# Hybrid decoder step on eight cores: one VectorE step and four 1 MB transfers change their place beside the q units

## The chip, the cores and the metric

The kernel runs on one Trainium2 chip, as one program on its 8 NeuronCores (cores 0 to 3 are one die, 4 to 7 the other). The metric is the device time in microseconds (us) of the slowest core. The cores do not talk to each other.

## The reference

One layer of a hybrid decoder. One input projection of the residual stream (1024 prompt tokens, and 8 sample streams of 4 tokens) feeds three head groups: an RG-LRU with a causal convolution and a linear recurrence, a Mamba-2 scan (SSD) with its own convolution, and a cross-attention into 256 memory tokens with 4 heads of 256. Their outputs are gated, mixed by one output projection, added to the residual and normalized. The part around the change is the attention, the memory's K and V (which are outputs too), and the decay of the scan:

```python
mk = (memf @ w_mem_k[l].astype(f32)).reshape(bp, N_MEM, MEM_HEADS, MEM_HEAD_DIM)
mv = (memf @ w_mem_v[l].astype(f32)).reshape(bp, N_MEM, MEM_HEADS, MEM_HEAD_DIM)
...
s = jnp.einsum('blhd,bmhd->bhlm', q, mem_k.astype(f32)) * (MEM_HEAD_DIM ** -0.5)
pr = jax.nn.softmax(s, axis=-1)
o = jnp.einsum('bhlm,bmhd->blhd', pr, mem_v.astype(f32)).reshape(bsz, seqlen, D_XA)
xa_out = o * jax.nn.silu(xa_gate)
...
acum = jnp.cumsum(da, axis=2)
```

For the prompt, `mem_k` and `mem_v` are the `mk` and `mv` just computed. For the samples they are the cached keys and values of the inputs.

## The kernel before, in words

**Tiling.** Each core owns 128 prompt tokens and one sample stream of 4 tokens (132 columns, `OT`). The recurrences need all earlier tokens, so each core also projects the whole window of 1024 + 4 columns for the channels of the two recurrences. Everything is laid out channels on partitions, tokens on columns.

**The weight stream.** All large weights come as 92 units of 128x1024 floats (512 KB), in the order in which TensorE uses them, through six slots of the buffer `wraw` (`SLOTS`, 6). SP sends them with `load_unit` (L385): the load of unit n waits until TensorE has used unit n-6 (`unit_used`), and then it is issued at L388. All transfers of the kernel, stores too, are issued by SP one after the other, on one queue of 16 DMA engines. An SP instruction that waits holds back all that is behind it.

**The order of the work.** `make_schedule` (L74) writes out one list of steps by hand. TensorE, ScalarE and VectorE each walk through that list, and each does its own part of every step. Ahead of the change's place it has 8 units K (keys of the memory), 8 units V (values, in two banks; the last unit, V7, completes `("V", 4, 1)`), and DT (the time step of the scan, L565). Then come 8 units Q (q of the own tokens, L511), 8 units XG (the attention's gate, L511), and between the XG units the attention: AS (scores, L575), BS (scores of the samples against the cached keys `ck`, L584), AT and BPT (transposes), AO (output with `vm`, L607), BO (output of the samples with the cached values `cv`, L616), BOT. Behind that P0 begins, the first unit of the scan's projection (L493 to L495), with DTT (L653) behind its first third.

**VectorE there.** Each Q step copies its bank to `q` (L1051). The steps DTA, DTB, DTC, DTH and DTF compute the time step and the decay on 16 partitions. DTF (L1130 to L1137) makes a mask with three memsets, runs the decay's running sum over 1028 columns (L1133) and makes three small copies of it, which DTG (L1141) reads later. AS reduces the scores (L1001) and makes `b_q` (L1061), with which BS begins. XGS multiplies a gate with its tanh (L1008) and so sets the bank free.

**ScalarE there.** It takes units apart into a high part, three units ahead of the step it is at (`hi_units`, L771; `AHEAD` is 3). At XG5 this is P0, and the instruction waits until P0's weights have landed; the tanh of the gates (L823) and the copies out of banks (L778) stand behind it in its queue.

**Transfers around the change.** Cached keys (`ck`, 1 MB) go out behind the load of Q3, cached values (`cv`, 1 MB) behind that of Q6, the store of K (`kT`, 1 MB) behind that of XG1, and the store of V (`vm`, 1 MB) behind that of XG4; six small loads (L422) stand behind XG2. The first one has a wait for V7 ahead of it, and each store has one for the copy of its last bank out of PSUM.

Of the kernel before, what the change touches and what calls it, by code (L numbers as in the profile page):

```python
# [37 lines left out]
Q = SEQ // CORES  # L38
# [35 lines left out]
def make_schedule():  # L74

    s = [("K", t) for t in range(NT)] + [("V", t) for t in range(NT)] + [("DT", 0)]
    for t, chain in enumerate(("DTA", "DTB", "DTC", "DTH", "DTF")):
        s += [("Q", t), (chain, 0)]
    s += [("Q", 5), ("Q", 6), ("Q", 7), ("XG", 0), ("AS", 0), ("XG", 1), ("XGS", 0), ("AS", 1), ("XG", 2), ("XGS", 1), ("BS", 0),
          ("XG", 3), ("XGS", 2), ("AT", 0), ("XG", 4), ("XGS", 3), ("AT", 1), ("BPT", 0), ("DTG", 0), ("XG", 5), ("AO", 0),
          ("XGS", 4), ("DTD", 0), ("XG", 6), ("BO", 0), ("XGS", 5), ("XG", 7), ("XGS", 6), ("DTE", 0), ("XGS", 7), ("AO", 1),  # L90
          ("BOT", 0), ("MIXA", 0)]

    def thirds(name, i):
        return [(name, i), (name + "M", i), (name + "L", i), (name + "X", i)]
    s += [("P", 0), ("DTT", 0)] + thirds("P", 0)[1:] + [("C", 0), ("C", 1), ("OX", 0), ("OX", 1), ("CV", 0)]
    s += thirds("P", 1)[:3] + [("CS", 0), ("S", 0), ("PX", 1), ("OX", 2), ("OX", 3), ("BT", 0), ("OX", 4), ("CV", 1)]
    s += thirds("P", 2)[:3] + [("S", 1), ("PX", 2), ("BT", 1), ("CB", 0), ("SMP", 0), ("EA", 0), ("OX", 5), ("BC", 0), ("EA", 1),
                               ("EA", 2), ("CV", 2), ("OX", 6), ("OX", 7)]

    for t in range(NT + 1):  # L100
        first, middle, end, copy = thirds("P", 3 + t) if t < NT - 1 else thirds("R", t - NT + 1)
        s += [first] + ([("ST", t - 1)] if t else []) + [middle] + ([("S", 2 + t)] if t < NT else [])
        s += [("ZS", t - 1)] if t else []
        s += [end] + ([("YO", t - 1)] if t else []) + ([("Z", t), ("XT", t)] if t < NT else []) + [copy]
        s += [("SQ", t - 1)] if t else []
        s += [] if t < NT else [("RMS", 1), ("GT", 0), ("G", 1), ("GU", 0), ("GS", 0), ("GV", 0)]
        s += [("BC", t + 1)] if t < 3 else [("RMS", 0)] if t == 4 else [("G", 0)] if t == 7 else []
        s += [("CV", 3 + t) if t < NT - 1 else ("RCV", t - NT + 1)]
    s += [("FA", 0)]
    for i in range(2, NT):  # L110
        first, middle, end, copy = thirds("R", i)
        s += [first, middle, ("FB", i - 2), end, ("GS", i - 1), copy, ("RCV", i), ("GT", i - 1), ("G", i),
              ("GU", i - 1)]
        s += [("OS", i - 2)] if i == 2 else []
        s += [("GV", i - 1), ("FA", i - 1), ("OR", i - 2)]
    s += [("FB", 6), ("GS", 7), ("GT", 7), ("OS", 1), ("GU", 7), ("OS", 2), ("GV", 7), ("OS", 3), ("FA", 7), ("OR", 6), ("FB", 7),
          ("OS", 4), ("OS", 5), ("OS", 6), ("OS", 7), ("OR", 7), ("LN", 0)]
    return s


SCHEDULE = make_schedule()
WINDOW = dict(P=0, PM=1, PL=2, R=0, RM=1, RL=2)
GATE_PARTS = dict(GT=0, GU=1, GV=2)
# [68 lines left out]
def hybrid_step(nc, A, O):  # L192
    with ExitStack() as top:
# [127 lines left out]
        def filled(*key):  # L321

            k, n = TURN[key]
            return ready[k], n + 1

        def emptied(*key):

            k, n = TURN[key]
            return read[k], n + 1
# [54 lines left out]
        def _(sp):  # L384
# [16 lines left out]
            def store(dst, src):  # L401
                sp.dma_start(dst, src).then_inc(stored, 16)
# [5 lines left out]
            for n in range(1, UNITS):  # L408
                load_unit(n)
                kind, i = ORDER[n]  # L410
# [8 lines left out]
                if kind == "XG" and i == 2:  # L419
                    for dst, src in ((r_state[:], A["rg_state"]), (r_h0[:], A["rg_h0"]), (c_state[:], A["ssd_state"]),  # L420
                                     (chan[:], A["chan_par"]), (lnp[:], A["ln"]), (keep[:], A["c_keep"])):
                        sp.dma_start(dst, src).then_inc(late_in, 16)  # L422
                if kind == "Q" and i == 3:
                    sp.wait_ge(*filled("V", 4, 1))
                    sp.dma_start(ck[:], A["cache_k"]).then_inc(ck_in, 16)
                if kind == "Q" and i == 6:
                    sp.dma_start(cv[:], A["cache_v"]).then_inc(cv_in, 16)
                if kind == "XG" and i == 1:
                    sp.wait_ge(*emptied("K", NT - 1, 0))
                    store(O["mem_kT"], kT[:])  # L430
                if kind == "XG" and i == 4:
                    sp.wait_ge(*emptied("V", 4, 1))
                    store(O["mem_v"], vm[:])
                if kind == "P" and i == 2:
# [1052 lines left out]
```

## Time and profile before

| what | value |
|---|---|
| median of 3 runs | 505.29 us |
| lowest, highest | 500.17, 505.44 us |
| the profiled execution's own time | 503.31 us |
| its span (slowest core, first to last instruction) | 501.5 us, core 4 |
| spans of the 8 cores | 496.1 to 501.5 us |
| TensorE busy (matmul) | 467.3 us, 93% |
| VectorE, ScalarE, GpSimd busy | 299.7, 191.3, 82.2 us |
| DMA | 62.29 MB, 124 GB/s over the span |

The profile is one execution, and the page is that of its slowest core. Times within it count from that core's first instruction. The execution's own time is 1.8 us longer than the longest span (503.31 less 501.5). A wait in square brackets behind an instruction is the idle time of its engine ahead of it, and who ended it.

### The profile page before, as it was taken

What the parts mean: (1) busy time and instruction counts of PE and PEld (TensorE: products, weight loads), DVE (VectorE), ACT (ScalarE), POOL (GpSimd) and SP (SyncE); (2) the same over time, 40 slices, a digit from 0 to 9 for tenths busy, and PEclk for the clock granted to TensorE, in tenths of its full rate; (3) what the DMA queues carried; (4) which work ended last, traced back from release to release, by engine and by line L of the source; (5) the groups of instructions that cost most, each with busy time, mean ns of one, the idle gap of its engine ahead of it and who ended that gap; (6) DMA issues with size and microseconds to landing.
All of it is one profiled execution on the core that took longest, in us unless ns stands there. A gap on an engine that the chain in (4) does not pass through costs nothing.

```text
span 501.5 us, 7777 instructions; the slowest of 8 cores (496.1 to 501.5 us)
## 1 busy us (share of the span) xinstructions
PE 467.3 (93%) x3156; PEld 434.1 (87%) x3156; DVE 299.7 (60%) x557; ACT 191.3 (38%) x314; POOL 82.2 (16%) x48
## 2 busy tenths in 40 slices
PE   2899998989999999999999999979999999997883
PEld 2897798879999999999999999968898898896782
DVE  3348537644554877856855964646955855856463
ACT  4565441331033222212122112037566566567512
POOL 1256100010110720220220300022022022000000
PEclk9999999999999999999999999989999999999787
DMA  8999589970732321121121110263245045044201
GB/s 215 309 321 322 181 244 282 300 241 4 264 135 88 128 85 41 44 85 41 45 86 42 43 43 1 84 172 94 75 105 137 18 120 136 10 129 162 74 20 43
DMA packets 19691, 62.29 MB, mean 124 GB/s; under 512 B 3656, under 2 KB 5064, under 8 KB 19144
## 3 DMA queue, kind: packets, MB, share of 16 engines
q1 hardware_dynamic: 19656, 61.80, 40.3%
q8 instruction: 25, 0.41, 0.3%
q14 instruction: 10, 0.08, 0.1%
HBM read 58.04 MB, written 3.76 MB: 123 GB/s over the span
## 4 chain that ended last, share of the span: by engine, by line
PE 79%; DMA 7%; DVE 5%; ACT 5%; issue 2%; POOL 1%; SPq 1%; ACTq 0%
PE bank L493 16%; PE bank L495 15%; PE bank L494 15%; PE bank L511 13%; DMA wraw<-in_w_stream 7%; PE bank L747 5%; PE bank L716 2%; PE bank L640 2%; PE bank L565 1%; PE bank L706 1%; ACT r_tva L932 1%; PE bank L730 1%; POOL wlo L476 1%; PE bank L755 1%; ACT whi L771 1%
## 5 line engine op out<-in xcount | busy, mean ns | idle before, releaser
L493 PE MATMUL bank<-xs,whi 128*128 128x344 f32 (+1 forms) x432 | 140.5, 325 | 0.2 <-ACT r_tva L932 0.2
L494 PE MATMUL bank<-xs,whi 128*128 128x344 f32 (+1 forms) x432 | 137.7, 319 | 0.0
L495 PE MATMUL bank<-xs,wlo 128*128 128x344 f32 (+1 forms) x432 | 137.4, 318 | 0.0
L476 POOL TENSOR_TENSOR wlo<-wraw,whi 128x1024 fp32r<-128x1024 f32 x26 | 64.4, 2480 | 137.1 <-ACT whi L771 136.0
L493 PEld LDWEIGHTS bank<-xs,whi 128*128 128x128 f32 x432 | 81.2, 188 | 2.6 <-issue 1.5
L495 PEld LDWEIGHTS bank<-xs,wlo 128*128 128x128 f32 x432 | 81.2, 188 | 0.0
L494 PEld LDWEIGHTS bank<-xs,whi 128*128 128x128 f32 x432 | 81.1, 188 | 0.0
L511 PEld LDWEIGHTS bank<-xo,wraw 128*128 128x128 f32 x544 | 64.9, 192 | 3.3 <-issue 1.3
L511 PE MATMUL bank<-xo,wraw 128*128 128x132 f32 (+1 forms) x544 | 67.2, 280 | 0.3 <-DMA wraw<-in_w_stream 0.3
L474 POOL CAST whi<-wraw 128x1024 fp32r<-128x1024 f32 x14 | 16.5, 1176 | 207.3 <-DMA wraw<-in_w_stream 207.3
L790 ACT ACTIVATE xpad<-bank 128x344 f32<-128x344 f32 x36 | 16.5, 459 | 87.7 <-PE bank L495 87.5
L1015 DVE SCALAR_TENSOR_TENSOR cy<-xpad,c_par,cy 128x1031 f32<-128x1031 f32 x30 | 43.5, 1449 | 1.1
L747 PE MATMUL bank<-cy,w_rg 128*128 128x344 f32 (+1 forms) x96 | 36.0, 489 | 5.5 <-ACT r_tva L932 5.3
L932 ACT ACTIVATE r_tva<-bank,r_der 128x344 f32<-128x344 f32 (+1 forms) x48 | 25.7, 548 | 25.9 <-PE bank L747 25.1
L1015 DVE SCALAR_TENSOR_TENSOR cy<-xpad,r_par,cy 128x1031 f32<-128x1031 f32 x24 | 31.0, 1293 | 0.8
L747 PEld LDWEIGHTS bank<-cy,w_rg 128*128 128x128 f32 x96 | 16.9, 198 | 16.1 <-issue 9.3
L493 PE MATMUL bank<-m_h,whi 128*128 128x256 f32 x64 | 19.4, 303 | 10.5 <-DVE wlo L975 10.5
L771 ACT ACTIVATE whi<-wraw 128x1024 fp32r<-128x1024 f32 x20 | 21.0, 1055 | 19.3 <-DMA wraw<-in_w_stream 19.3
L1316 DVE TENSOR_TENSOR yt<-EA,bank 128x132 f32<-128x132 f32 x8 | 2.3, 292 | 39.1 <-PE bank L731 39.1
L792 ACT ACTIVATE xpad<-bank 128x336 f32<-128x336 f32 x18 | 8.1, 452 | 42.0 <-PE bank L495 42.0
L1350 DVE TENSOR_TENSOR r_tva<-r_tva,r_sq 128x1031 f32<-128x1031 f32 x8 | 13.2, 1650 | 18.2 <-ACT r_sq L951 18.2
L493 PEld LDWEIGHTS bank<-m_h,whi 128*128 128x128 f32 x64 | 13.1, 204 | 10.9 <-DVE wlo L975 10.9
(265 smaller groups left out, 725.2 us busy)
## 6 DMA issues: line engine op xcount, KB each, us to landing
wraw<-in_w_stream SPq DMA_DIRECT2D x92, 512.0 KB, 5.8
x_raw<-in_xT SPq DMA_DIRECT2D x8, 514.0 KB, 10.9
m_raw<-in_memT SPq DMA_DIRECT2D x4, 256.0 KB, 7.0
ck<-in_cache_k SPq DMA_DIRECT2D x1, 1024.0 KB, 6.0
cv<-in_cache_v SPq DMA_DIRECT2D x1, 1024.0 KB, 7.7
out_mem_kT<-kT SPq DMA_DIRECT2D x1, 1024.0 KB, 12.9
out_mem_v<-vm SPq DMA_DIRECT2D x1, 1024.0 KB, 14.3
w_rg<-in_w_rg SPq DMA_DIRECT2D x8, 128.0 KB, 2.5
```

Of the source, the lines that this page charges most:

```text
L474: nc.gpsimd.tensor_copy(hi, wraw[:, n % SLOTS, :]).then_inc(pool_hi, 1)
L476: nc.gpsimd.tensor_tensor(lo, wraw[:, n % SLOTS, :], hi.bitcast(F32), ALU.subtract).then_inc(lo_pool, 1)
L493: mm(out, lh, rh, start=first, stop=False, skip_group_check=skip)
L494: mm(out, lh, rl, start=False, stop=False, skip_group_check=skip)
L495: return mm(out, ll, rh, start=False, stop=last, skip_group_check=skip)
L511: last = mm(out[:, 0:w], wraw[:, n % SLOTS, k * P:(k + 1) * P], src[:, k, cols], start=k == 0, stop=k == NT - 1)
L747: give(mm(o[:, 0:c1 - c0], w_rg[:, i % 2, p, :], cy[:, i % 2, c0:c1], start=True, stop=True), kind, i, p)
L771: fn(hi_of(n), wraw[:, n % SLOTS, :], ACT.Copy).then_inc(hi_done, 1)
L790: fn(dst[:, K1 + c0:K1 + c1], bank[:, k, 0:c1 - c0], ACT.Copy).then_inc(read[k], 1)
L932: fn(r_tva[i % 2][:, p, c0:c1], bank[:, k, 0:c1 - c0], ACT.Tanh, scale=0.5, bias=r_der[:, 1 + p, i:i + 1]).then_inc(read[k], 1)
L1015: ins = stt(o, src[:, first - K1 + k:last - K1 + k], w[:, k:k + 1], o, ALU.mult, ALU.add)
L1350: tt(r_v[:, cols], r_v[:, cols], r_sq[:, cols], ALU.mult).then_inc(rg_b, 1)
```

## The change

In the hand-written list DTF moves from behind Q4 to behind Q7. On SP, the two loads `ck` and `cv` and the two stores of K and V all stand behind the load of Q5, in that order and with the waits that they had. The load of Q4 and of Q5 now stands ahead of them. Nothing else is changed: every instruction is still there, with the same banks.

```diff
@@ -83,9 +83,9 @@
     s = [("K", t) for t in range(NT)] + [("V", t) for t in range(NT)] + [("DT", 0)]
-    for t, chain in enumerate(("DTA", "DTB", "DTC", "DTH", "DTF")):
+    for t, chain in enumerate(("DTA", "DTB", "DTC", "DTH")):
         s += [("Q", t), (chain, 0)]
-    s += [("Q", 5), ("Q", 6), ("Q", 7), ("XG", 0), ("AS", 0), ("XG", 1), ("XGS", 0), ("AS", 1), ("XG", 2), ("XGS", 1), ("BS", 0),
+    s += [("Q", 4), ("Q", 5), ("Q", 6), ("Q", 7), ("DTF", 0), ("XG", 0), ("AS", 0), ("XG", 1), ("XGS", 0), ("AS", 1), ("XG", 2), ("XGS", 1), ("BS", 0),
@@ -420,15 +420,12 @@
-                if kind == "Q" and i == 3:
+                if kind == "Q" and i == 5:
                     sp.wait_ge(*filled("V", 4, 1))
                     sp.dma_start(ck[:], A["cache_k"]).then_inc(ck_in, 16)
-                if kind == "Q" and i == 6:
                     sp.dma_start(cv[:], A["cache_v"]).then_inc(cv_in, 16)
-                if kind == "XG" and i == 1:
                     sp.wait_ge(*emptied("K", NT - 1, 0))
                     store(O["mem_kT"], kT[:])
-                if kind == "XG" and i == 4:
                     sp.wait_ge(*emptied("V", 4, 1))
                     store(O["mem_v"], vm[:])
```

On SP's queue of before, from the last loads ahead of V7's end to the unit behind the V store. The loads of `wraw` are in order Q2 and Q3 (the first row), Q4, Q5, Q6, Q7, XG0, XG1, XG2, XG3, XG4 and XG5; `v_unit` and `bank_readyN` are semaphores that TensorE raises, `bank_readN` are raised when a bank has been read.

```order
L388 DMA wraw<-in_w_stream 128x1024 [waits v_unit] x2
L425 DMA ck<-in_cache_k 128x2048 [waits bank_ready2]
L388 DMA wraw<-in_w_stream 128x1024 [waits v_unit]
L388 DMA wraw<-in_w_stream 128x1024 [waits bank_ready2]
L388 DMA wraw<-in_w_stream 128x1024 [waits bank_ready5]
L427 DMA cv<-in_cache_v 128x2048
L388 DMA wraw<-in_w_stream 128x1024 [waits bank_ready6]
L388 DMA wraw<-in_w_stream 128x1024 [waits bank_ready7]
L388 DMA wraw<-in_w_stream 128x1024 [waits bank_ready0]
L402 DMA out_mem_kT<-kT 128x2048 [waits bank_read6]
```

The same place now. The loads of `wraw` are Q2, Q3 and Q4 (first row), Q5, and behind the four large transfers Q6, Q7, XG0, XG1.

```order
L388 DMA wraw<-in_w_stream 128x1024 [waits v_unit] x3
L388 DMA wraw<-in_w_stream 128x1024 [waits bank_ready2]
L425 DMA ck<-in_cache_k 128x2048 [waits bank_ready2]
L426 DMA cv<-in_cache_v 128x2048
L402 DMA out_mem_kT<-kT 128x2048 [waits bank_read6]
L402 DMA out_mem_v<-vm 128x2048 [waits bank_read2]
L388 DMA wraw<-in_w_stream 128x1024 [waits bank_ready5]
L388 DMA wraw<-in_w_stream 128x1024 [waits bank_ready6]
L388 DMA wraw<-in_w_stream 128x1024 [waits bank_ready7]
L388 DMA wraw<-in_w_stream 128x1024 [waits bank_ready0]
```

Q4's load no longer stands behind the wait for V7 and behind `ck`. Q5's load stands ahead of `ck`, and the 4 MB of `ck`, `cv`, K and V are all ahead of the load of Q6. The two stores no longer stand among the XG units.

On VectorE before, from the copy of Q4 to the first softmax (AS0):

```order
L1051 COPY q<-bank 128x132
L1130 MEMSET d_lo 16x1028
L1131 MEMSET d_lo 16x8
L1132 MEMSET d_lo 16x1
L1133 SCALAR_TENSOR_TENSOR d_cum<-d_lo,d_hi 16x1028
L1135 COPY d_ac<-d_cum 16x132
L1136 COPY d_last<-d_cum 16x8
L1137 COPY d_last<-d_cum 16x1
L1051 COPY q<-bank 128x132 x3
L1001 TENSOR_REDUCE a_mx<-bank 128x2
L1002 TENSOR_SCALAR a_mx<-a_mx 128x2
```

The same stretch of VectorE now (line numbers are three lower in the changed kernel):

```order
L1048 COPY q<-bank 128x132 x4
L1127 MEMSET d_lo 16x1028
L1128 MEMSET d_lo 16x8
L1129 MEMSET d_lo 16x1
L1130 SCALAR_TENSOR_TENSOR d_cum<-d_lo,d_hi 16x1028
L1132 COPY d_ac<-d_cum 16x132
L1133 COPY d_last<-d_cum 16x8
L1134 COPY d_last<-d_cum 16x1
L998 TENSOR_REDUCE a_mx<-bank 128x2
L999 TENSOR_SCALAR a_mx<-a_mx 128x2
```

The copies of Q5, Q6 and Q7 are now ahead of the seven instructions of DTF, and the first of them that is late is the reduction of AS0. TensorE's, ScalarE's and GpSimd's own instructions stand in the same order as before.

## Rows read from the trace of the kernel before

**Rows 1.** Cores of the execution: span and mean granted clock of TensorE
```profile
core 0: 501.3 us, clock 0.979
core 4: 501.5 us, clock 0.979
```
**Rows 2.** Chain of waits that ended last: shares of the span by engine
```profile
PE 79%; DMA 7%; DVE 5%; ACT 5%; issue 2%; POOL 1%; SPq 1%; ACTq 0%
```
**Rows 3.** Timeline of TensorE, core 4: start, length, line, operation, count, idle before
```profile
60.08 7.60 PE L565 MATMUL bank<-xs,d_ws 128*48 128x344 f32 x48
67.52 16.36 PE L511 MATMUL bank<-xo,wraw 128*128 128x132 f32 x144
85.37 1.97 PE L575 MATMUL bank<-kT,q 128*128 128x256 f32 x8 [1.49 <-DVE q L1051]
...
98.84 2.07 PE L511 MATMUL bank<-xo,wraw 128*128 128x132 f32 x16 [0.27 <-DMA wraw<-in_w_stream]
...
106.83 1.09 PE L616 MATMUL bank<-cv,b_pt 128*32 128x256 f32 x16 [2.34 <-DVE xgate L1008]
...
115.63 0.74 PE L653 MATMUL bank<-ident,d_ts 48*128 48x48 f32 x9
```
**Rows 4.** Chain of waits in order of time, core 4
```profile
92.69 12.52 DMA wraw<-in_w_stream
...
106.28 0.18 ACT xgate L823
```
**Rows 5.** Timeline of ScalarE, core 4
```profile
105.23 1.06 ACT L771 ACTIVATE whi<-wraw 128x1024 fp32r<-128x1024 f32 x1 [5.97 <-DMA wraw<-in_w_stream]
```
**Rows 6.** Timeline of VectorE, core 4
```profile
80.84 0.92 DVE L1130 MEMSET d_lo<- 16x1028 f32 x1 [0.16 <-issue]
...
84.48 0.13 DVE L1137 COPY d_last<-d_cum 16x1 f32<-16x1 f32 x1
84.54 0.68 DVE L1051 COPY q<-bank 128x132 f32<-128x132 f32 x3
87.37 0.69 DVE L1001 TENSOR_REDUCE a_mx<-bank 128x2 f32<-128x512 f32 x1 [2.15 <-PE bank L575]
```
**Rows 7.** Timeline of SP's issues, core 4
```profile
60.27 0.33 SPq L425 DMA_DIRECT2D ck<-in_cache_k  x1
60.64 9.20 SPq L388 DMA_DIRECT2D wraw<-in_w_stream  x3
...
83.53 1.01 SPq L402 DMA_DIRECT2D out_mem_v<-vm  x1
```
**Rows 8.** DMA issues, core 4: count, KB each, us from issue to landing
```profile
ck<-in_cache_k SPq DMA_DIRECT2D x1, 1024.0 KB, 6.0
...
out_mem_kT<-kT SPq DMA_DIRECT2D x1, 1024.0 KB, 12.9
out_mem_v<-vm SPq DMA_DIRECT2D x1, 1024.0 KB, 14.3
```
**Rows 9.** Windows, core 4: length, busy us by engine, then granted clock, DMA share, GB/s
```profile
20.00:40.00 20.00, 19.77 (x152) 18.93 (x152) 9.16 (x7) 12.19 (x18) 11.48 (x5) 1.00 0.99 316
80.00:105.00 25.00, 22.74 (x189) 21.05 (x187) 14.10 (x45) 4.76 (x17) 0.00 (x0) 1.00 0.99 299
85.00:90.00 5.00, 4.63 (x29) 4.36 (x30) 1.79 (x7) 1.19 (x5) 0.00 (x0) 1.00 0.91 229
90.00:95.00 5.00, 5.00 (x48) 4.23 (x48) 2.86 (x9) 1.66 (x8) 0.00 (x0) 1.00 1.01 381
```
**Rows 10.** Timeline of TensorE, core 0
```profile
85.37 1.97 PE L575 MATMUL bank<-kT,q 128*128 128x256 f32 x8 [1.24 <-DVE q L1051]
...
112.78 0.74 PE L653 MATMUL bank<-ident,d_ts 48*128 48x48 f32 x9
...
331.96 0.81 PE L738 MATMUL bank<-EA,mean_w 128*128 128x132 f32 x2 [3.70 <-ACT EA L914]
```
**Rows 11.** Window of core 0 (columns as in rows 9)
```profile
330.00:340.00 10.00, 7.81 (x28) 5.97 (x29) 3.73 (x8) 5.45 (x9) 1.21 (x1) 0.66 0.22 90
```

## Prediction

> **What bounds the kernel now.** I read the list of cores first. The slowest is core 4 with 501.5 us, but core 0 ends 0.2 us before it, both at a mean clock of 0.979 [rows 1]. So a gain counts only if both have it. Next the shares of the chain of waits: TensorE carries 79% of it and DMA 7% [rows 2]. The kernel is bound by TensorE's instructions, which the change leaves alone. What can be had is its idle time in this place. Third, TensorE's timeline there [rows 3]: it waits three times between V7's end at 60.1 us and DTT at 115.63. It waits 1.49 us ahead of AS0 for VectorE's copy of Q7, 0.27 us ahead of XG5 for its unit, and 2.34 us ahead of BO for a gate's bank.
>
> The first wait's cause stands in VectorE's timeline [rows 6]. DTF runs from 80.84 to 84.61 us (84.48 and 0.13), and the copies of Q5, Q6 and Q7 come behind it in one piece. TensorE had Q7 and XG0 done at 83.88 (67.52 and 16.36, nine units of 1.82 us). The third wait looks like VectorE's, but the chain in order of time shows another cause [rows 4]: P0's load goes out at 92.69 and takes 12.52 us. ScalarE stands idle for 5.97 us for it [rows 5], with the tanh of XG4 behind it, and only then can VectorE empty the bank that BO writes. So the 2.34 us are a wait for DMA, passed on over two engines. The unit is late because the queue is full: from 80 to 105 us the DMA share is 0.99 at 299 GB/s [rows 9], while the two stores take 12.9 and 14.3 us to land [rows 8].
>
> Last, a core of the other die [rows 10]. Core 0 starts AS0 at 85.37, like core 4, after a wait of 1.24 us. It reaches DTT at 112.78, core 4 at 115.63: it has none of the DMA waits (2.85 us less). Nevertheless it ends as late. At 331.96 it waits 3.70 us, and in the 10 us from 330 its clock is 0.66 [rows 11]. That mean of 1.2 and 2.4 GHz (0.5 and 1.0) puts 6.8 of 10 us at the lower level, where half the work is lost: 3.4 us. Part of each core's end is thus decided there.
>
> **The change, part by part.**
>
> DTF behind Q7: no instruction is added or taken. The copies of Q5 to Q7 come without delay, and TensorE's wait ahead of AS0 goes: minus 1.49 us on core 4, minus 1.24 on core 0. DTF itself lasts 3.77 us. Q7 ends at 82.06 (67.52 and eight times 1.82), its copy at about 82.3, so DTF ends at about 86.1. Late next is the reduction of AS0: TensorE has AS0 ready 1.8 us after 83.88, at 85.7, and the reduction begins at about 86.1 where it began at 87.37 [rows 6]. That is earlier than before and no wait for TensorE, as AS1 and three XG units lie between it and the first transpose. DTG, which reads DTF's results, is far behind. Cost nothing; without TensorE's XG0 and AS0 as cover it would cost the 3.77 us.
>
> The four transfers beside Q5: `ck` went at 60.27, directly ahead of the loads of Q4 and Q5 [rows 7]. Now Q4 goes before V7 ends, as soon as V6 has been used, and Q5 at 60.1. Then SP issues the four in about 2.5 us (0.33 to 1.01 each in [rows 7]), a time at which its next duty is Q6's load at 69.3, when Q0 has been used. No duty of SP is late. The V store's wait for ScalarE's copy lasts less than 1 us and holds back nothing but itself.
>
> What is late is data. Now 4.19 MB stand ahead of Q6's load in the queue, with Q5's unit and its own 5.24 MB from 60.2 us on. TensorE wants Q6 at 67.52 and six times 1.82, at 78.4 us. `ck` alone, on a queue that was nearly empty, took 6.0 us [rows 8]; 1.05 MB at 316 GB/s are 3.3, so 2.7 us lie around a transfer. Q6 then lands at 62.9 plus 5.24 MB over the rate, and the rate is the unknown. The rows bound it: 381 GB/s gives 76.7 (no wait), 316 gives 79.5, 299 gives 80.4, 229 gives 85.8, a wait of 7.4 us [rows 9]. I take 316, the stretch in which the queue was always full and of which the load stream is most like this one, and so a wait of 1.1 us. It is the same for all cores, as all do this at the same time. Behind Q6 a unit takes 1.66 us at that rate, less than TensorE's 1.82, so there is no second wait.
>
> The Trainium skill (DMA: Bandwidth & Descriptors, section on queues, rings and completion order) says that each DMA engine consumes the descriptors of a ring in order. That speaks against this change: Q6 cannot pass the 4 MB. The 12.52 us of P0's load in a full queue [rows 4] agree. Without that rule Q6 would be there after about 5 us and the wait of 1.1 us would be nothing.
>
> The stores gone from among the XG units: the queue loses 2.1 MB of the stretch from 75 to 98 us and 1.05 MB of `cv` ahead of Q7. P0 would be sent at about 92.3 and land by about 98 (79.5, ten units of 1.66, and 2, my guess, for the six small loads), ahead of 99.3, when ScalarE asks for it (105.23 less 5.97). So the waits of 0.27 and 2.34 us go: minus 2.61 us on core 4, nothing on core 0, which has none. Late next behind P0's load is nothing that I can find: from DTT on TensorE works without a gap until it reaches the recurrences' gates.
>
> **The sum.** Core 4: minus 1.49, 0.27 and 2.34, plus 1.1, is minus 3.0 us, a span of 498.5. Core 0: minus 1.24, plus 1.1, is minus 0.1, and its span stays at 501.2 us. Core 0 is then the slowest. The execution lies 1.8 us over the span (503.31 less 501.5), so the time is 503.0 us, 0.3 us less than the profiled one. The median of the three runs, 505.29, is 2.0 us over the profiled execution, and the lowest, 500.17, is 3.1 us under it; 503.0 lies between them and I leave it there.
>
> **The rivals.**
>
> *Q6 is in time.* The rate is as high as in the best 5 us, 381 GB/s. For it: fewer bytes are left for the other stretches, and single cores without waits exist. Against it: no stretch of 10 us or more in the rows has it. Then core 0 gains 1.24 and core 4 4.1 us: 501.3 less 1.24 plus 1.8 gives 501.9 us.
>
> The Trainium skill (HBM Reference, specifications) gives two cores of a pair about 358 GB/s each when both stream. By that figure, an estimate, Q6 would land at 77.5 and not be waited for. The trace has 316 where all eight stream [rows 9], so the measured rate decides.
>
> *Slower: Q6's wait drops the clock.* Writes and reads of all cores fall together, and the rate is that of 85 to 90 us, 229 GB/s, or little better. Its place is TensorE ahead of Q6. The point from which it decides is a wait of some 3.7 us, as core 0's, after which the clock was 0.66 for 10 us [rows 10, 11]; that needs 5.24 MB in 19.2 us, 273 GB/s or less. Its price is at least 3.7 and 3.4 us. Core 0: 501.3 less 1.24 plus 7.1, plus 1.8, gives 509.0 us. For it: 229 is a measured rate for a stretch with a store in it. Against it: that stretch also held six small loads, and the mean over 25 us is 299.
>
> *Nothing arrives at the end.* The gain moves TensorE against its wait ahead of the recurrences, where cores of the same lead end differently: core 0 loses there the 2.85 us it was ahead of core 4. What is gained before could be lost there: 503.3 us, as the profiled execution. This is also what remains if the change does what it says and the wait for Q6 eats all of it.
>
> **How the numbers follow.** The forecast 0.50, nothing arrives 0.18, Q6 in time 0.20, slower 0.12. The likeliest is 503.0 us. Shares of it: one per cent is about 5 us, and that is about what a measurement of this kernel can tell from no change, since three runs of it lie 5.3 us apart. Of the first three cases nearly all lies within 1%; some of Q6 in time, and a share of the scatter, is faster by more: 0.11. Slower by more are the slower case and a little of the scatter: 0.10. Within 1%: 0.79. The range goes from the gain case less 2 us of scatter, 499.7, to 507.0, between the median plus its scatter and the slower case's 509.0.
>
> **What would show it.** In the profile of the changed kernel: no wait of TensorE ahead of AS0 (L572 there); the reduction of AS0 right behind DTF; a wait of about 1 us for the unit at Q6, over 3.5 us in the slower rival, none in the other; no wait of ScalarE for P0 and none of TensorE ahead of BO; the V store landed by about 78 us. From AS0 to DTT core 4 should take 27.4 us as core 0 does now, where it took 30.3. I am wrong if Q6 lands after 82 us, if later units are waited for too, or if the cores' ends differ from before by more than their leads at DTT, which would make the clock the cause.

## The result, and the profile after

The changed kernel takes 507.18 us (median of 20 runs, lowest 505.21), the kernel before 505.37 us beside it (20 runs, lowest 500.17). The ratio is 1.0048, with a 95% interval of 1.0029 to 1.0067: slower by half a per cent, where a faster 503.0 us was forecast, and 0.2 us above the range's end of 507.0. Three of the 20 executions of each kernel were 5 to 11% longer, with a die at a lower clock, and the ratio compares the means of the other 17 (504.5 and 506.8 us). The profiled execution took 505.85 us, 2.5 us more than that of before.

The cores of it (four of eight), to be set beside [rows 1]:

```profile
core 0: 503.9 us, clock 0.983
...
core 2: 496.4 us, clock 0.986
...
core 4: 504.1 us, clock 0.979
...
core 7: 498.1 us, clock 0.983
```

Core 4 and core 0, the two slowest of before, are 2.6 us longer each. The shares of the chain of waits that ended last, engine by engine:

```profile
PE 81%; DMA 7%; ACT 4%; DVE 3%; issue 1%; SPq 1%; POOL 1%; ACTq 0%
```

VectorE's share has gone from 5% to 3%, TensorE's has grown by as much [rows 2]. Where that is shows TensorE's timeline on core 4, which answers to [rows 3]; lines are three lower now:

```profile
60.16 7.60 PE L562 MATMUL bank<-xs,d_ws 128*48 128x344 f32 x48
67.60 10.96 PE L508 MATMUL bank<-xo,wraw 128*128 128x132 f32 x96
83.07 7.33 PE L508 MATMUL bank<-xo,wraw 128*128 128x132 f32 x48 [4.51 <-DMA wraw<-in_w_stream]
90.24 1.89 PE L572 MATMUL bank<-kT,q 128*128 128x256 f32 x8
...
108.69 1.09 PE L613 MATMUL bank<-cv,b_pt 128*32 128x256 f32 x16
...
117.50 0.74 PE L650 MATMUL bank<-ident,d_ts 48*128 48x48 f32 x9
```

All three waits of before are gone: nothing stands ahead of AS0 (L572), of XG5, or of BO (L613). In their place stands one wait of 4.51 us ahead of Q6, after 96 matmuls (Q0 to Q5). And a second loss has no bracket: the 48 matmuls of Q6, Q7 and XG0 take 7.33 us. In the same kernel core 7 waits 1.40 us there and does the same 48 in 5.67:

```profile
79.03 5.67 PE L508 MATMUL bank<-xo,wraw 128*128 128x132 f32 x48 [1.40 <-DMA wraw<-in_w_stream]
```

On core 4 that is 1.66 us more, and the clock is where they went. The windows show it (columns as in [rows 9]: the last three are granted clock, DMA share and GB/s):

```profile
60.00:65.00 5.00, 5.00 (x34) 3.83 (x33) 0.00 (x0) 1.58 (x3) 0.00 (x0) 1.00 0.88 225
65.00:70.00 5.00, 5.00 (x40) 4.49 (x39) 0.40 (x2) 1.96 (x4) 0.00 (x0) 1.00 0.89 272
70.00:75.00 5.00, 5.00 (x47) 5.00 (x46) 3.40 (x6) 2.67 (x4) 0.00 (x0) 1.00 1.05 362
75.00:80.00 5.00, 3.56 (x32) 3.36 (x30) 4.04 (x5) 2.21 (x3) 0.00 (x0) 1.00 0.98 225
80.00:85.00 5.00, 1.93 (x11) 1.93 (x12) 0.96 (x3) 0.00 (x0) 0.00 (x0) 0.87 1.00 325
85.00:90.00 5.00, 5.00 (x37) 5.00 (x36) 1.51 (x3) 0.00 (x0) 0.00 (x0) 0.78 0.87 249
```

Before, TensorE worked through 85 to 95 us at 1.00 [rows 9]. Now the mean of the two levels, 1.2 and 2.4 GHz, is 0.87 and 0.78 over the ten microseconds that hold the wait's end and what follows it. The last column shows the other half: with a share of 0.87 to 1.05 the queue moves 225 to 362 GB/s, and 225 also in a stretch with a share of 0.98.

The transfers, from SP's timeline and the DMA issues of core 4, which answer to [rows 7, 8]:

```profile
60.73 0.43 SPq L425 DMA_DIRECT2D ck<-in_cache_k  x1
61.20 0.43 SPq L426 DMA_DIRECT2D cv<-in_cache_v  x1
61.67 0.47 SPq L402 DMA_DIRECT2D out_mem_kT<-kT  x1
62.19 1.31 SPq L402 DMA_DIRECT2D out_mem_v<-vm  x1
69.59 7.53 SPq L388 DMA_DIRECT2D wraw<-in_w_stream  x5
```

```profile
ck<-in_cache_k SPq DMA_DIRECT2D x1, 1024.0 KB, 10.1
...
out_mem_v<-vm SPq DMA_DIRECT2D x1, 1024.0 KB, 19.8
```

```profile
wraw<-in_w_stream SPq DMA_DIRECT2D x1, 512.0 KB, 13.4
```

The last row is that of the window around 69.59, Q6's load alone. It lands at 83.0 us (69.59 and 13.4), where 79.5 was forecast. By the prediction's own formula, from 60.2 us on and with 2.7 us around a transfer, 5.24 MB took 20.1 us: 261 GB/s, not 316. SP was in time for everything: the four were issued in 2.8 us, and the next duty came at 69.59.

ScalarE's instruction on P0, for [rows 5], has no idle time ahead of it any more:

```profile
103.94 1.06 ACT L768 ACTIVATE whi<-wraw 128x1024 fp32r<-128x1024 f32 x1
```

VectorE's timeline, for [rows 6], has DTF behind the last copy of a q unit and the reduction of AS0 right behind DTF:

```profile
88.64 0.30 DVE L1048 COPY q<-bank 128x132 f32<-128x132 f32 x1 [1.97 <-PE bank L508]
89.08 0.92 DVE L1127 MEMSET d_lo<- 16x1028 f32 x1
...
92.73 0.13 DVE L1134 COPY d_last<-d_cum 16x1 f32<-16x1 f32 x1
92.79 0.67 DVE L998 TENSOR_REDUCE a_mx<-bank 128x2 f32<-128x512 f32 x1
```

The reduction (92.79) begins 2.55 us after TensorE has begun AS0 (92.79 less 90.24), and TensorE waits for none of it.

Over all cores, the time from DT's first matmul to DTT's first (on core 4 after: 117.50 less 60.16, 57.34 us) is a good measure of this place. It has a floor of 50.9 us, found below on cores without any wait in it.

| core | wait ahead of Q6, us | DT to DTT after | before |
|---|---|---|---|
| 0 | 4.02 | 56.87 | 52.70 |
| 1 | 2.69, and 1.41 ahead of Q7 | 55.54 | 52.65 |
| 2 | 1.53 | 52.76 | 52.62 |
| 3 | 4.28 | 57.12 | 52.62 |
| 4 | 4.51 | 57.34 | 55.55 |
| 5 | 4.55 | 57.90 | 56.79 |
| 6 | 3.45 | 57.62 | 53.31 |
| 7 | 1.40 | 52.58 | 52.64 |
| mean | 3.5 (with core 1's second) | 55.97 | 53.61 |

The mean is 2.4 us longer, and 0.0048 of 505 us is 2.4 us. Behind DTT the mean of the eight cores changes by 0.3 us, but single cores end there from 1.8 us earlier to 2.6 us later than before, so the effect of this place can't be read off the end of one core.

### The profile page after: what moved, and what is told of

Read it like the earlier page. It is cut to its first block, busy times and chain, and to the rows that moved or that the text cites. A ratio compares the mean times of both kernels' runs of the same rounds, so it can differ in the third digit from the quotient of the medians.

```text
span 504.1 us, 7777 instructions; the slowest of 8 cores (496.4 to 504.1 us)
## 1 busy us (share of the span) xinstructions
PE 467.8 (93%) x3156; PEld 435.1 (86%) x3156; DVE 304.4 (60%) x557; ACT 191.0 (38%) x314; POOL 82.5 (16%) x48
## 4 chain that ended last, share of the span: by engine, by line
PE 81%; DMA 7%; ACT 4%; DVE 3%; issue 1%; SPq 1%; POOL 1%; ACTq 0%
PE bank L508 16%; PE bank L490 15%; PE bank L492 15%; PE bank L491 15%; DMA wraw<-in_w_stream 7%; PE bank L744 5%; PE bank L713 2%; PE bank L637 2%; PE bank L562 1%; PE bank L703 1%; ACT r_tva L929 1%; PE bank L727 1%; POOL wlo L473 1%; PE bank L752 1%; PE bank L604 1%
## 5 line engine op out<-in xcount | busy, mean ns | idle before, releaser
L473 POOL TENSOR_TENSOR wlo<-wraw,whi 128x1024 fp32r<-128x1024 f32 x26 | 65.6, 2526 | 138.7 <-ACT whi L768 137.6
L508 PE MATMUL bank<-xo,wraw 128*128 128x132 f32 (+1 forms) x544 | 68.6, 283 | 4.5 <-DMA wraw<-in_w_stream 4.5
L508 PEld LDWEIGHTS bank<-xo,wraw 128*128 128x128 f32 x544 | 66.2, 195 | 7.5 <-DMA wraw<-in_w_stream 4.7
L1347 DVE TENSOR_TENSOR r_tva<-r_tva,r_sq 128x1031 f32<-128x1031 f32 x8 | 16.1, 2008 | 18.3 <-ACT r_sq L948 18.3
## 6 DMA issues: line engine op xcount, KB each, us to landing
out_mem_v<-vm SPq DMA_DIRECT2D x1, 1024.0 KB, 19.8
```

What stands on the lines that cost most here:

```text
L473: nc.gpsimd.tensor_tensor(lo, wraw[:, n % SLOTS, :], hi.bitcast(F32), ALU.subtract).then_inc(lo_pool, 1)
L508: last = mm(out[:, 0:w], wraw[:, n % SLOTS, k * P:(k + 1) * P], src[:, k, cols], start=k == 0, stop=k == NT - 1)
L1347: tt(r_v[:, cols], r_v[:, cols], r_sq[:, cols], ALU.mult).then_inc(rg_b, 1)
```

## The experiments

Three theories stood at the start. **A**: the bytes ahead of Q6 in the one queue in order make the loss; what and in which order they are doesn't matter. **B**: it is the stores, which are slow beside loads. **C**: the place of DTF costs something, or gains nothing. A fourth question came from the traces: is the clock a cause of its own, behind the wait? Each run has DT to DTT of its one profiled execution as mean over the cores (lowest to highest), and, from all its executions, the ratio against the kernel before with its interval.

### DTF moved alone

The list of the changed kernel, with SP's transfers where they were before. Against the kernel before:

```diff
-    for t, chain in enumerate(("DTA", "DTB", "DTC", "DTH", "DTF")):
+    for t, chain in enumerate(("DTA", "DTB", "DTC", "DTH")):
         s += [("Q", t), (chain, 0)]
-    s += [("Q", 5), ("Q", 6), ("Q", 7), ("XG", 0), ("AS", 0),
+    s += [("Q", 4), ("Q", 5), ("Q", 6), ("Q", 7), ("DTF", 0), ("XG", 0), ("AS", 0),
```

> Only DTF is moved behind Q7; the four transfers stand where they stood before. Theory A (the loss is the 4 MB of transfers ahead of Q6's load in one queue, and TensorE's wait for Q6): TensorE has no wait for Q6 and none ahead of AS0, and from DT to DTT the cores that had no DMA wait before (0 to 3 and 7) take 51.2 us where they took 52.7. The cores whose P0 landed late (4, 5, 6) gain little, as TensorE reaches BO up to 1.5 us sooner and waits as much longer. Ratio to before 0.996 to 1.000. Rival C (DTF's new place costs, by the reduction of AS0 behind it): a wait of TensorE for the softmax behind AS0, 1 us or more, and a ratio over 1.002.

Measured: 53.56 us (50.9 to 55.78), ratio 1.0003 [0.9978, 1.0028]. The wait ahead of AS0 was gone on all cores, and core 3 had no wait at all: the 50.9 us of the floor. The other seven had waits that the queue causes. Core 1's timeline of TensorE:

```profile
95.70 2.07 PE L511 MATMUL bank<-xo,wraw 128*128 128x132 f32 x16 [1.70 <-DMA wraw<-in_w_stream]
...
108.37 1.09 PE L616 MATMUL bank<-cv,b_pt 128*32 128x256 f32 x16 [1.84 <-DVE xgate L1008]
```

TensorE, freed of its wait, comes to the XG units earlier, and six cores wait ahead of BO where two did before. That fits a full queue which takes the gain back, but it is not shown for every core: core 7 lost 2.08 us and then clock ahead of Q7, behind the cached values, where DTF has no part. Three of the five cores for which 51.2 us was expected took 54.9 to 55.8. The ratio says that DTF's move gains nothing here. That is not C yet, as the run on the old list below shows.

### The transfers moved alone

Against the changed kernel, as all that follow:

```diff
-    for t, chain in enumerate(("DTA", "DTB", "DTC", "DTH")):
+    for t, chain in enumerate(("DTA", "DTB", "DTC", "DTH", "DTF")):
-    s += [("Q", 4), ("Q", 5), ("Q", 6), ("Q", 7), ("DTF", 0), ("XG", 0),
+    s += [("Q", 5), ("Q", 6), ("Q", 7), ("XG", 0),
```

> Only the transfers are moved beside Q5; DTF stands behind Q4 as before. Theory A: TensorE waits 1.4 to 4.6 us for Q6 as in the changed kernel, and where that wait is over 3.4 us the clock falls behind it and costs another 1.6 to 3 us. The wait ahead of AS0 is gone as well, hidden by the wait for Q6, so the time is that of the changed kernel: ratio to before 1.003 to 1.007. Rival C: without DTF's move the loss is smaller by 1 us or more, ratio under 1.002.

Measured: 56.54 us (53.17 to 58.47), ratio 1.0047 [1.0023, 1.007]. The waits ahead of Q6 were 1.68 to 5.49 us. The loss of the whole change is thus that of its transfers. The wait ahead of AS0 was gone here too: VectorE runs DTF while TensorE waits for Q6, and the copies of the q units are no longer late. In the changed kernel DTF's move buys nothing that the wait for Q6 would not have covered.

### Only the cached keys and values beside Q5

```diff
                     sp.dma_start(cv[:], A["cache_v"]).then_inc(cv_in, 16)
+                if kind == "XG" and i == 1:
                     sp.wait_ge(*emptied("K", NT - 1, 0))
                     store(O["mem_kT"], kT[:])
+                if kind == "XG" and i == 4:
                     sp.wait_ge(*emptied("V", 4, 1))
                     store(O["mem_v"], vm[:])
```

> DTF behind Q7; the two loads of cached keys and values beside Q5, the two stores where they stood before. 2.1 MB are ahead of Q6's load instead of 4.2. Theory A (what counts is the bytes ahead of Q6, at about 270 GB/s whichever way they go): Q6 lands at 60.2 + 2.7 + 3.15 MB / 0.27 = 74.6 us, ahead of 78.4, no wait; P0 lands some 3 us sooner than before, and the waits ahead of BO are under 1 us. Ratio 0.993 to 0.998. Theory B (the stores are what slows the queue) expects the same here. If a wait of over 1 us for Q6 stands, both fall, and the cached loads at 60 us are the cause.

Measured: 52.98 us (50.89 to 55.8), ratio 0.9974 [0.9941, 1.0006]. No core waited for Q6. With the stores among the XG units BO waited 0.8 to 2.83 us on five cores, and a unit 0.71 and 1.08 us on two of these.

### Only the stores beside Q5

```diff
                 if kind == "Q" and i == 5:
-                    sp.wait_ge(*filled("V", 4, 1))
-                    sp.dma_start(ck[:], A["cache_k"]).then_inc(ck_in, 16)
-                    sp.dma_start(cv[:], A["cache_v"]).then_inc(cv_in, 16)
                     sp.wait_ge(*emptied("K", NT - 1, 0))
                     store(O["mem_kT"], kT[:])
                     sp.wait_ge(*emptied("V", 4, 1))
                     store(O["mem_v"], vm[:])
+                if kind == "XG" and i == 1:
+                    sp.wait_ge(*filled("V", 4, 1))
+                    sp.dma_start(ck[:], A["cache_k"]).then_inc(ck_in, 16)
+                if kind == "XG" and i == 4:
+                    sp.dma_start(cv[:], A["cache_v"]).then_inc(cv_in, 16)
```

> The mirror of the run with the caches: DTF behind Q7, the two stores beside Q5, the load of cached keys behind XG1 and of cached values behind XG4, where the stores stood. Again 2.1 MB ahead of Q6. Theory A: no wait for Q6 (lands at about 74.6 us), ratio 0.993 to 0.998. Theory B (stores run at half the rate of loads or hold up the units behind them): Q6 lands 3 us or more later than in the run with the caches at Q5, with a wait of TensorE for it of 1 us or more on most cores, ratio 0.998 or more.

Measured: 51.26 us (50.89 to 52.26), ratio 0.9927 [0.99, 0.9954], 503.45 us. Only cores 0, 2 and 4 waited, 0.3 to 0.87 us. As the reason for Q6's lateness B falls with this pair: beside Q5 the stores were the faster ones, and over all cores the V store landed after 8.2 to 11.3 us there, the cached values after 8.4 to 13.7. The DMA issues of core 2 in this run, and behind them the cached values of the run before:

```profile
out_mem_v<-vm SPq DMA_DIRECT2D x1, 1024.0 KB, 10.1
```

```profile
cv<-in_cache_v SPq DMA_DIRECT2D x1, 1024.0 KB, 12.2
```

and windows of core 2, first with the stores beside Q5, then with the cached keys and values:

```profile
65.00:70.00 5.00, 5.00 (x37) 4.19 (x36) 0.00 (x0) 2.01 (x5) 0.00 (x0) 1.00 1.00 417
```

```profile
65.00:70.00 5.00, 5.00 (x38) 4.18 (x36) 0.00 (x0) 2.01 (x5) 0.00 (x0) 1.00 1.00 247
```

In both the queue is full (share 1.00). With the stores it moves 417 GB/s, with the loads 247. The mean of the eight cores in this stretch is 355 and 265.

What the pair leaves open is the other end. The same 2.1 MB stand ahead of Q6 in both, yet this run is 1.7 us faster from DT to DTT. With the stores among the XG units BO waited up to 2.83 us on five cores, with the cached loads there up to 0.87 us on three. Bytes in order do not tell these two apart, so A explains the wait for Q6 and not the whole difference, and a cost of stores among the XG units is not ruled out.

### Stores beside Q5, cached keys beside Q6, cached values beside XG1

The same two lines as in the last diff, at other places:

```diff
+                if kind == "Q" and i == 6:
+                    sp.wait_ge(*filled("V", 4, 1))
+                    sp.dma_start(ck[:], A["cache_k"]).then_inc(ck_in, 16)
+                if kind == "XG" and i == 1:
+                    sp.dma_start(cv[:], A["cache_v"]).then_inc(cv_in, 16)
```

> DTF behind Q7, the two stores beside Q5, cached keys behind Q6's load and cached values behind that of XG1. The run with the stores at Q5 and the cached loads behind XG1 and XG4 left the queue at 138 to 146 GB/s from 70 to 75 us and still had waits of 0.3 to 1.0 us on four cores. Theory A (bytes in order; what helps is to send in the idle stretch and keep Q6 clear): Q6 is in time, Q7 lands 3 us later than there and is just in time, P0 lands 2 to 3 us sooner, and no core waits for more than 0.3 us: 50.9 us from DT to DTT on all cores, ratio 0.989 to 0.995. Rival: Q7 and XG0 come late behind the cached keys, waits of 1 us or more there, ratio 0.995 to 1.000.

Measured: 51.85 us (50.89 to 52.69), ratio 0.9963 [0.9931, 0.9995]. No core waited for Q6; Q7 or XG0 were 0.15 to 1.19 us late on six cores, and XG3 0.18 us on a seventh. The megabyte behind Q6 is ahead of Q7, and it is paid there.

### Three of the four beside Q5

```diff
                 if kind == "Q" and i == 5:
...
                     store(O["mem_v"], vm[:])
+                    sp.wait_ge(*filled("V", 4, 1))
+                    sp.dma_start(ck[:], A["cache_k"]).then_inc(ck_in, 16)
+                if kind == "XG" and i == 1:
+                    sp.dma_start(cv[:], A["cache_v"]).then_inc(cv_in, 16)
```

> Three of the four transfers beside Q5 (both stores, then cached keys), cached values behind XG1; DTF behind Q7. 3.1 MB are ahead of Q6's load. Theory A: at 2.1 MB Q6 had some 4 us in hand, at 4.2 MB it was 1.4 to 4.6 us late, so here it comes 0 to 1 us late, and the clock stays up. Ratio 0.993 to 0.999. Rival (the loss of the changed kernel comes from the cached loads beside weight loads, not from the bytes): a wait of 2 us or more for Q6.

Measured: 52.96 us (51.87 to 54.92), ratio 0.9966 [0.9936, 0.9995]. Q6 was late on six cores by 0.32 to 2.18 us. Between 2.1 MB (no core late) and 4.2 MB (all cores late, 1.40 to 4.55 us) this run lies where A wants it.

### All four, stores ahead of the cached keys and values

```diff
                 if kind == "Q" and i == 5:
...
                     store(O["mem_v"], vm[:])
+                    sp.wait_ge(*filled("V", 4, 1))
+                    sp.dma_start(ck[:], A["cache_k"]).then_inc(ck_in, 16)
+                    sp.dma_start(cv[:], A["cache_v"]).then_inc(cv_in, 16)
```

> As the changed kernel, but the two stores stand ahead of the two cached loads; all four beside Q5. The same 4.2 MB are ahead of Q6. Theory A: Q6 lands as late as in the changed kernel, waits of 1.4 to 4.6 us, ratio to before 1.002 to 1.007. Rival (the order of the four decides, as stores alone finished 2 us sooner than cached loads alone): the wait is shorter by 2 us or more on all cores, ratio under 1.001.

Measured: 57.09 us (55.26 to 58.86), ratio 1.0065 [1.0034, 1.0097]. All cores waited for Q6, 3.2 to 5.61 us. The order of the four gives nothing back: with either order the sum ahead of Q6 is 4.2 MB and every core is late.

### The stores beside Q5, on the old list

SP's transfers as in the kernel with only the stores beside Q5 (cached keys at XG1, values at XG4), and the list of before:

```diff
-    for t, chain in enumerate(("DTA", "DTB", "DTC", "DTH")):
+    for t, chain in enumerate(("DTA", "DTB", "DTC", "DTH", "DTF")):
```

> The transfers as in the run with the stores at Q5 (cached loads behind XG1 and XG4), with DTF at its old place behind Q4. Theory A: TensorE waits 1.2 to 1.5 us ahead of AS0 on every core, and the time is worse than that run's by that: ratio to before 0.994 to 0.998. If DTF's move is worth nothing on the whole, the ratio is 0.993 as there.

Measured: 52.62 us (52.61 to 52.64) on all cores, ratio 0.9947 [0.9921, 0.9973]. Every core had the same one wait:

```profile
85.35 1.97 PE L574 MATMUL bank<-kT,q 128*128 128x256 f32 x8 [1.49 <-DVE q L1050]
```

With the new list 51.26 us and 0.9927: DTF's move is worth 1.4 us of the mean, once nothing else is late. C falls. Its gain in the total, 0.002 of 505 us, is 1.0 us, but the two intervals overlap, and the ratio of the old list rests on four executions.

### The wait for Q6 filled with work

To tell the clock from the wait, TensorE did useless matmuls into Q6's bank ahead of its wait for the unit. They add work and change no output.

```diff
+if (kind, i) == ("Q", 6):
+    o = take("Q", 6, 0)
+    for j in range(40):
+        mm(o[:, 0:OT], xo[:, j % NT, 0:P], xo[:, j % NT, 4:XOWN], start=True, stop=True)
```

> The changed kernel with 40 matmuls (128x132, of the own tokens with themselves, into Q6's bank ahead of Q6's own product, which overwrites them) where TensorE would wait for Q6: some 4.5 us of work that gives nothing. Theory A (behind a wait of 3.4 us or more the clock falls, and this costs another 1.6 to 3 us on the cores that wait longest): now no core's clock falls there, and every core takes 55.3 to 56 us from DT to DTT, which is 1.3 to 2 us less than the worst cores of the changed kernel (56.9 to 57.9) and 2.5 us more than its best (52.6, 52.8). Ratio to before 1.000 to 1.005. Rival (the loss behind the wait has another cause, such as late XG units): the worst cores stay at 56.9 or more, ratio 1.005 or more.

Measured: 59.90 us on all cores, ratio 1.0088 [1.0059, 1.0117]. The filler was twice too long: 40 instructions of 0.23 us are 9.0 us, and 50.9 and 9.0 are the 59.9. It says only that the clock stays at 1.00 where TensorE stays busy. The same with 19 of them, 4.3 us, as long as the waits:

```diff
-    for j in range(40):
+    for j in range(19):
```

> The filled wait once more at the right size: the run before had 40 matmuls of 0.23 us, 9 us instead of the 4.5 meant, and all cores took 59.9 us at full clock. Now 19 of them, 4.3 us, in the changed kernel ahead of Q6. Theory A (the clock falls behind a wait of 3.4 us or more and costs 1.6 to 3 us): cores whose unit lands within the 4.3 us take 50.9 + 4.3 = 55.2 us from DT to DTT, those whose unit lands up to 0.5 us later 55.7, all at a granted clock of 1.00, against 56.9 to 57.9 on the five worst cores of the changed kernel. Ratio to before 1.000 to 1.005, no worse than the changed kernel although 4.3 us of work are added. Rival (the clock is not the cause of the loss behind the wait): the worst cores stay at 56.9 us or more.

Measured: 55.57 us (55.17 to 56.38), ratio 1.0047 [1.0024, 1.007]. Core 0's timeline of TensorE (it counts two matmuls for each of the 19) and its window of 80 to 85 us:

```profile
78.94 4.44 PE L517 MATMUL bank<-xo 128*128 128x132 f32 x38
83.51 5.67 PE L508 MATMUL bank<-xo,wraw 128*128 128x132 f32 x48
```

```profile
80.00:85.00 5.00, 4.87 (x44) 4.67 (x43) 1.47 (x4) 0.00 (x0) 0.00 (x0) 1.00 0.96 276
```

The three units take 5.67 us again and the clock is 1.00, where in the changed kernel core 0 needs 7.34 us for them behind 4.02 us of idleness. The slowest core takes 56.4 us here and 57.9 in the changed kernel, though there are 4.3 us of useless work on every core. The clock is thus a cause of its own, worth some 1.6 us on a core that waits so long. On all eight cores the clock stayed at 1.00 from 80 to 95 us, also on two that still waited 0.53 and 0.77 us. The total shows no gain; that the filler also costs the cores that waited 1.4 us only is the likely reason.

### The cached keys earlier, the cached values behind the small loads

The stores beside Q5, the cached keys behind XG0, and the cached values behind XG2, where the six small loads stand ahead of them:

```diff
+                if kind == "XG" and i == 0:
+                    sp.wait_ge(*filled("V", 4, 1))
+                    sp.dma_start(ck[:], A["cache_k"]).then_inc(ck_in, 16)
+                if kind == "XG" and i == 2:
+                    sp.dma_start(cv[:], A["cache_v"]).then_inc(cv_in, 16)
```

> DTF behind Q7, the two stores beside Q5, cached keys behind XG0's load and cached values behind XG2's and the six small loads. Between the run with ck behind Q6 (where Q7 came 0.2 to 1.2 us late) and the run with ck behind XG1 (where BO waited up to 0.9 us). Theory A: Q6, Q7 and XG0 are clear, XG1 lands at about 86 and is just in time, P0 half a us sooner than with XG1 and XG4; all cores within 50.9 to 51.5 us from DT to DTT, ratio 0.990 to 0.995. Rival: XG1 is late by 0.5 us or more and the run is no better than the one with XG1 and XG4.

Measured: 52.49 us (50.89 to 56.8), ratio 0.9946 [0.9923, 0.9969]. XG3's unit was 1.0 to 1.7 us late on five cores, and on core 4 much more:

```profile
96.55 3.16 PE L510 MATMUL bank<-xo,wraw 128*128 128x132 f32 x16 [4.17 <-DMA wraw<-in_w_stream]
```

Its 16 matmuls took 3.16 us, not 2.07, at a granted clock of 0.64 in the window of 95 to 100 us. It is the same pair of prices as at Q6: the wait, and the clock behind it.

### The best one again

> The run with the stores at Q5 and the cached loads behind XG1 and XG4 once more, beside the one above on the same chip, as its interval (0.990 to 0.995) decides whether it beats the kernel before: ratio 0.991 to 0.996, DT to DTT 50.9 to 52.3 us.

The kernel with only the stores beside Q5, a second time: 51.16 us (50.9 to 51.96), ratio 0.9922 [0.9893, 0.995], 501.54 us against 505.42. It is 0.7 to 0.8% faster than the kernel before, twice, and beats the change by more than one per cent.

### All of them side by side

| kernel | ahead of Q6, MB | DT to DTT, mean, us | against before, us | mean span of the cores against before, us | ratio |
|---|---|---|---|---|---|
| before | 1.0 | 53.61 | | | |
| DTF alone | 1.0 | 53.56 | -0.1 | 0.0 | 1.0003 |
| cached at Q5 | 2.1 | 52.98 | -0.6 | -0.7 | 0.9974 |
| stores at Q5 | 2.1 | 51.26 | -2.4 | -2.9 | 0.9927 |
| the same again | 2.1 | 51.16 | -2.5 | -3.2 | 0.9922 |
| the same, old list | 2.1 | 52.62 | -1.0 | -1.8 | 0.9947 |
| stores Q5, keys Q6, values XG1 | 2.1 | 51.85 | -1.8 | -2.1 | 0.9963 |
| stores Q5, keys XG0, values XG2 | 2.1 | 52.49 | -1.1 | -2.6 | 0.9946 |
| three at Q5 | 3.1 | 52.96 | -0.7 | -1.1 | 0.9966 |
| the change | 4.2 | 55.97 | +2.4 | +2.7 | 1.0048 |
| transfers alone | 4.2 | 56.54 | +2.9 | +2.5 | 1.0047 |
| stores first | 4.2 | 57.09 | +3.5 | +3.2 | 1.0065 |

The mean span is that of all eight cores over all executions that the ratio uses; for the change it is that of the two profiled executions.

The rest of the span behind DTT has a mean of 385.4 us before and 384.1 to 385.7 in all of these. The ratio follows this one place, with 0.7 to 1.7 us on top in six of the seven faster runs. The mean span, which is not set by the slowest core alone and not by one execution, follows it closer: it has 0.1 to 0.8 us on top in six of them, and 1.5 us in the run with the keys at XG0, where one core with a wait of 4.17 us weighs on the profiled execution. What is left of it has no cause that a run shows.

## Why the prediction was wrong

It failed in the term for Q6's wait, put at 1.1 us where 4.51 us were measured, and in the clock behind that wait, which the forecast put at nothing. The forecast also started from a low baseline (point 9).

1. **The bound, and where TensorE idles: right.** The three waits had the causes that the chain gave them. All three went.
2. **DTF at no cost, the wait ahead of AS0 gone: right as to the wait.** Its place cost nothing. Its worth was 1.4 to 1.7 us (52.62 less 51.26, or less the floor of 50.9) where no unit was late. Under the wait for Q6 it was worth nothing, as the kernel with the transfers alone lost that wait too.
3. **SP's duties in time: right**, four issues in 2.8 us.
4. **The waits of XG5 and BO gone, minus 2.61 us on core 4: right.** ScalarE waits for P0 no more, and from AS0 to DTT core 4 took 27.3 us (117.50 less 90.24), where 27.4 was forecast.
5. **Q6's wait, 1.1 us at 316 GB/s: wrong, and the step that failed.** It was 4.51 us at 261 GB/s on core 4. The V store, ahead of it in the queue, landed at 82.0 us (62.19 and 19.8), where about 78 was forecast. The mechanism was right, the size was not. The 316 GB/s came from a stretch of pure loads. In the place itself, core 4 had 225 to 362. The term lay within its own bounds (none to 7.4 us), but I took the value near the good end. The stretch nearest in kind was the one with a store in it, 229 GB/s, and it was given to the slower rival.
6. **"The same for all cores": wrong.** The cores' waits lay from 1.40 to 4.55 us. Core 2 waited 1.53 us, and its windows show why:

```profile
60.00:65.00 5.00, 5.00 (x35) 3.92 (x33) 0.00 (x0) 1.97 (x4) 0.00 (x0) 1.00 1.00 362
65.00:70.00 5.00, 5.00 (x44) 4.80 (x43) 1.93 (x3) 0.98 (x2) 0.00 (x0) 1.00 0.98 316
```

   It moved 362 and 316 GB/s where core 4 moved 225 and 272. And the metric is the slowest core: a mean rate is the wrong number for it.
7. **No price for the clock in the forecast: wrong.** On core 4 the sum is now: the AS0 wait gone, -1.73 (52.62 less 50.89, the bracket's 1.49 and its edges); XG5 and BO, -2.61; Q6, +4.51; the clock, +1.66. That is +1.83 us, and 55.55 to 57.34 is +1.79.
8. **The sum for core 0, -0.1 us: wrong by the same two.** It has no waits for DMA to win back, so it pays 4.02 us and 1.67 us (7.34 less 5.67) against one gain of 1.8. That is +3.9, of the measured +4.17.
9. **The baseline: low, and luck could have hidden it.** The forecast was the profiled execution's 503.31 less 0.3 us, while the median of before was 505.37. So of the 4.2 us between 503.0 and 507.18 about half (2.1) is the choice of the baseline; 0.3 is the forecast gain that did not come, and 1.8 the loss by the medians. The range's end of 507.0 was near the result for its allowance for scatter, not because the wait and the clock stood in the sum.

Of the rivals, *Q6 in time* fell: every core waited. *Nothing arrives at the end* fell too: the rest of the span stayed within 385.4 and 385.7 us, and in the table a change in this place comes out in the mean span within 0.8 us, in both directions, but for one run. The *slower* one named the true mechanism, place and point: a wait of 3.7 us or more at 273 GB/s or less, and then the clock. Five cores were there or close to it (3.45 to 4.55 us). Its price for the clock, 3.4 us, was too high, as 1.7 to 3.0 us were measured (the 48 matmuls in 7.33 to 8.66 us, less 5.67); its 509.0 us is 1.8 above the result, the forecast 4.2 below it. It had a chance of 0.12, and that was too little.

The rule of the Trainium skill on order within a ring (DMA: Bandwidth & Descriptors, section on queues, rings and completion order) agrees with what the runs show: with 2.1, 3.1 and 4.2 MB ahead of it Q6 was late by nothing, up to 2.18, and up to 5.61 us, whatever the order of the four. The figure of the Trainium skill (HBM Reference, specifications), about 358 GB/s for each core of a pair, was not reached over this stretch, in which core 4 had 261. Single stretches of 5 us came to it or passed it (362 GB/s, 417 GB/s).

**What stays open.** Why does a queue that is full move 225 GB/s in one stretch and 362 in another (core 4 with 225 at a share of 0.98 from 75 to 80 us, core 2 with 362 at 1.00 from 60 to 65)? It isn't a matter of the core alone: core 7 waited 1.40 us in the changed kernel and 4.21 us with the transfers alone. That the cores share something is plausible, but no run here tried it. Why the stores beside Q5 ran at 417 GB/s where the cached loads ran at 247 was also only seen, and so was the longer wait ahead of BO with the stores among the XG units.

## What to carry to other kernels

Ahead of moving a transfer, count the bytes that then stand ahead of the next transfer that is waited for, and divide by the rate of the worst core in the worst stretch, not by the mean: here 2.1 MB ahead of Q6 were free for Q6, 3.1 MB made it up to 2.2 us late, and 4.2 MB 1.4 to 5.6 us. Behind a new wait of TensorE of 2 us or more expect the clock's price too, as it came behind 20 of the 23 such waits for a unit here. Set a forecast against the median of before, not against the one execution that was profiled. Spread the large transfers, and test each part of a change alone: the stores beside Q5 with DTF's move, and the cached loads later, were worth 0.7 to 0.8%.

## What the runs showed of the hardware that was not expected

**The clock behind a wait.** Over the timelines and windows of the changed kernel and of those with DTF alone, the transfers alone, three at Q5 and the stores first, there were 23 waits of TensorE of 2.08 us or more ahead of a unit of this place. Behind 20 of them the granted clock fell: behind 19 the 48 matmuls that need 5.67 us took 7.1 to 8.7, and behind one (2.08 us) 32 matmuls that need 3.87 took 5.54. Behind three it did not: 2.69, 3.20 and 3.55 us. Behind the waits of up to 1.72 us for Q6 in these kernels no such slow stretch followed (48 matmuls in 5.67 to 6.12 us). Of seven waits of 2.02 to 2.83 us ahead of BO, three (2.02, 2.17 and 2.83 us) were followed by a BO of 1.62 to 1.78 us where it takes 1.09, and four (2.51 and 2.54 us, and 2.34 and 2.41 us in the kernel before) were not. So a wait's length alone does not decide it.

**A core's rate in a full queue** lay between 200 GB/s (core 1 with the transfers alone, 75 to 80 us) and 417 GB/s (core 2 with only the stores beside Q5) in stretches of 5 us with a share of 0.98 to 1.00. The kind of transfer alone does not explain it: beside Q5 the stores ran faster than the cached loads (mean of the cores 355 against 265 GB/s from 65 to 70 us), but with all four there the same stretch had 298 GB/s with the stores first and 286 with the loads first, and among the XG units the stores did not come out ahead.
